# Sample state updates of a hybrid layer: four full-depth products, or two pairs of 32-token products

### What does this kernel compute?

```python
DEC_BATCH = 128; DEC_SEQ = 8        # 16 sequences of 8 tokens on each core
# GDN: one 128x128 state per sequence and head
S = S * gl_i[..., None, None] + jnp.einsum('bhcd,bhce->bhde', kd_i, v_new)
# SSM: one 64x128 state per sequence and head
chunk_states = jnp.einsum('nbhjs,nbhjp->nbhps', Bc * jnp.exp(a_last - Acum)[..., None], xdt)
h = h * al[..., None, None] + st
```

### Which lines change?

The operand has 512 columns: block j (of 4) holds the head's row of every token whose sequence is j modulo 4, and zero elsewhere. A product contracts over 32 tokens (four sequences) alone and takes the same 512 columns. Two such products, on neighbouring groups of 32 partitions, go into banks 0 and 2 one after the other; VectorE then reads eight sequences from the two banks. The pair of banks is one buffer. The operands have two buffers.

```diff
-    PSU = Ring([PB_[0][:, :], PB_[2][:, :]])
+    PSU = Ring([(PB_[0][:, :], PB_[2][:, :])])
-    SXZ = M.take("sxz", 2048)
+    SXZ = [M.take("sxz%d" % i, 512) for i in range(2)]
-    BZ = M.take("bz", 2048)
+    BZ = [M.take("bz%d" % i, 512) for i in range(2)]
...
         def su(h, s4):
-            b = bank(PSU, 'su', h, s4)
+            bs = bank(PSU, 'su', h, s4)
             pe.wait_ge(*C.at('sxz', h))
             pe.wait_ge(*C.at('skt', h // 4))
-            put(pe.matmul(b, tl(SKT, h), tl(SXZ, s4, 512), start=True, stop=True), 'su', h, s4)
+            for i in (0, 1):
+                r = slice(64 * s4 + 32 * i, 64 * s4 + 32 * i + 32)
+                ins = pe.matmul(bs[i], SKT[r, h * 128:(h + 1) * 128], SXZ[h % 2][r, :], start=True, stop=True)
+            put(ins, 'su', h, s4)
...
         def shu(b_, s4):
-            put(pe.matmul(b, tl(SXW, b_), tl(BZ, s4, 512), start=True, stop=True), 'shu', b_, s4)
+            for i in (0, 1):
+                r = slice(64 * s4 + 32 * i, 64 * s4 + 32 * i + 32)
+                ins = pe.matmul(bs[i], SXW[r, b_ * 128:(b_ + 1) * 128], BZ[g][r, :], start=True, stop=True)
+            put(ins, 'shu', b_, s4)
...
         def su(h, s4):          # on VectorE; shu in the same way
             dve.wait_ge(*C.at('ps', 'su', h, s4))
-            for i in range(4):
-                s = 4 * s4 + i
-                stt(st3[:, s, :], st3[:, s, :], EGLS3[:, s, h:h + 1], tl(PSU.of('su', h, s4), i), ALU.mult, ALU.add,
-                    *(('su', h, s4) if i == 3 else ('su_', h, s)))
+            for i in range(8):
+                s = 8 * s4 + i
+                stt(st3[:, s, :], st3[:, s, :], EGLS3[:, s, h:h + 1], tl(PSU.of('su', h, s4)[i // 4], i % 4), ALU.mult, ALU.add,
+                    *(('su', h, s4) if i == 7 else ('su_', h, s)))
...
         def sxz(h):             # on GpSimd; bz in the same way
             pool.wait_ge(*C.at('sxk', h))
-            if h > 0:
-                pool.wait_ge(*C.at('ps', 'su', h - 1, 3))
+            if h >= 2:
+                pool.wait_ge(*C.at('ps', 'su', h - 2, 1))
...
-            done(pool.tensor_tensor(v3(SXZ, 16), SXK[h % 2].unsqueeze(1).to_broadcast([128, 16, 128]), rm, ALU.mult), 'sxz', h)
+            done(pool.tensor_tensor(v3(SXZ[h % 2], 4), SXK[h % 2].unsqueeze(1).to_broadcast([128, 4, 128]), rm4, ALU.mult), 'sxz', h)
```

More of the change, by code:

```diff
@@ L812, in plan_sample_gdn @@
         p.add(P, ('so', h), 0.5, r, w)
-        p.add(L, ('sxz', h), 3.6, r, [(A, ('sxk', h))] + ([(P, ('su', h - 1, 3))] if h else [(P, ('y', 12, 15))]))
-        for s4 in range(4):
+        p.add(L, ('sxz', h), 1.2, r, [(A, ('sxk', h))] + ([(P, ('su', h - 2, 1))] if h >= 2 else [(P, ('y', 12, 15))]))
+        for s4 in range(2):
             w = [(L, ('sxz', h)), (A, ('skt', 1)), (P, ('sks', h, 3))]
-            if h == 0 and s4 < 2:
+            if h == 0 and s4 == 0:
                 w += DFREE
-            p.add(P, ('su', h, s4), 0.9, r, w, 'U', (V, ('su', h, s4)))
-            p.add(V, ('su', h, s4), 1.15, r, [(P, ('su', h, s4))])
-        p.add(S, ('sts', h), 0.4, r, [(V, ('su', h, 3))])
+            p.add(P, ('su', h, s4), 1.2, r, w, 'U', (V, ('su', h, s4)))
+            p.add(V, ('su', h, s4), 2.7, r, [(P, ('su', h, s4))])
+        p.add(S, ('sts', h), 0.4, r, [(V, ('su', h, 1))])
         p.add('dma', ('sts', h), 5.0, r, [(S, ('sts', h), 1.0)])
@@ L837, in plan_sample_gdn @@
         p.add('dma', ('wo', q), 20.0, r + 50, [(L, ('wo', q), 1.0)])
-    p.add(S, ('mixg',), 0.6, r + 50, [(S, ('smix', 1), 2.5), (P, ('su', 7, 3)), (P, ('str', 1))])
+    p.add(S, ('mixg',), 0.6, r + 50, [(S, ('smix', 1), 2.5), (P, ('su', 7, 1)), (P, ('str', 1))])
     p.add('dma', ('mixg',), 11.0, r + 50, [(S, ('mixg',), 1.0)])
@@ L876, in plan_sample_ssm @@
         p.add(V, ('smd', g), 1.3, r + 2, [(A, ('smx', 2 * g + 1)), (A, ('smx', 2 * g)), (V, ('scb',))])
-        p.add(L, ('bz', g), 3.6, r, [(A, ('sbt',)), (S, ('ssl',), 9.3)] + ([(P, ('shu', 3, 3))] if g else []))
+        p.add(L, ('bz', g), 1.2, r, [(A, ('sbt',)), (S, ('ssl',), 9.3)])
     for b in range(8):
@@ L892, in plan_sample_ssm @@
             p.add(P, ('syo', b, s4), 0.9, r, w)
+            if s4 % 2 == 0:
+                continue
             w = [(L, ('bz', g)), (V, ('sxt', g)), (A, ('alp',)), (P, ('sht', b, s4))]
-            if b == 0 and s4 < 2:
+            if k == 1:
                 w += DFREE
-            p.add(P, ('shu', b, s4), 0.9, r, w, 'U', (V, ('shu', b, s4)))
-            p.add(V, ('shu', b, s4), 1.15, r, [(P, ('shu', b, s4))])
+            p.add(P, ('shu', b, s4 // 2), 1.2, r, w, 'U', (V, ('shu', b, s4 // 2)))
+            p.add(V, ('shu', b, s4 // 2), 2.7, r, [(P, ('shu', b, s4 // 2))])
         p.add(A, ('syo', b), 0.3, r, [(P, ('syo', b, 3)), (S, ('ssl',))])
-        p.add(S, ('hns', b), 0.4, r, [(V, ('shu', b, 3))])
+        p.add(S, ('hns', b), 0.4, r, [(V, ('shu', b, 1))])
         p.add('dma', ('hns', b), 5.0, r, [(S, ('hns', b), 1.0)])
@@ L923, in make_order @@
 def make_order():
-    p = Plan({'D': 3, 'R': 3, 'U': 2})
+    p = Plan({'D': 3, 'R': 3, 'U': 1})
     plan_start(p)
@@ L1212, in build @@
     MS['s'] = S_.take("ms_s", 128)
+    RM4 = S_.take("rm4", 4)
     TMPA = Region(rbm_at, 21504).take("cw_rows", 2 * 2048 + 512 + 256)
@@ L1257, in build @@
     M = Region(CV_AT, 8 * NOUT * 2)
-    SXZ = M.take("sxz", 2048)
+    SXZ = [M.take("sxz%d" % i, 512) for i in range(2)]
+    M.at += 4096
     SRH, SXB, SXK = ([M.take("%s%d" % (n, i), 128) for i in (0, 1)] for n in ("srh", "sxb", "sxk"))
@@ L1782, in shu @@
             g = b_ // 4
-            b = bank(PSU, 'shu', b_, s4)
+            bs = bank(PSU, 'shu', b_, s4)
             pe.wait_ge(*C.at('sxw', g))
             pe.wait_ge(*C.at('bz', g))
-            put(pe.matmul(b, tl(SXW, b_), tl(BZ, s4, 512), start=True, stop=True), 'shu', b_, s4)
+            for i in (0, 1):
+                r = slice(64 * s4 + 32 * i, 64 * s4 + 32 * i + 32)
+                ins = pe.matmul(bs[i], SXW[r, b_ * 128:(b_ + 1) * 128], BZ[g][r, :], start=True, stop=True)
+            put(ins, 'shu', b_, s4)
         def syt(g):
@@ L1813, in pe_prog @@
                      sym=sym)
-        dense_last = [None] * 3
+        dense_last = None
         for name, *arg in ORDER['pe']:
-            if name in ('so', 'su', 'shu') and PSU.n == 0 and PSU.held[0] is None:
+            if name in ('so', 'su', 'shu') and dense_last is None:
                 dense_last = PSD.held
-                PSU.held = [dense_last[0], dense_last[2]]
+            if name in ('su', 'shu') and PSU.held[0] is None:
+                pe.wait_ge(*C.at(*dense_last[0]))
+                pe.wait_ge(*C.at(*dense_last[2]))
             steps[name](*arg)
-        PS8.held = [PSU.held[0], ('ssm', 1), PSU.held[1], *PSR.held, ('syo', 6), ('syo', 7)]
+        PS8.held = [PSU.held[0], ('ssm', 1), PSU.held[0], *PSR.held, ('syo', 6), ('syo', 7)]
         pe.wait_ge(*C.at('mixt_g'))
@@ L2999, in shu @@
             dve.wait_ge(*C.at('ps', 'shu', b, s4))
[L3000 to L3003, removed]
+            for i in range(8):
+                s = 8 * s4 + i
+                stt(hn[:, s, :], hn[:, s, :], ALP3[:, b, s:s + 1], tl(PSU.of('shu', b, s4)[i // 4], i % 4), ALU.mult, ALU.add,
+                    *(('shu', b, s4) if i == 7 else ('shu_', b, s)))
         def sy(g):
@@ L3038, in dve_prog @@
             steps[name](*arg)
-        dve.wait_ge(*C.at('ps', 'shu', 7, 3))
+        dve.wait_ge(*C.at('ps', 'shu', 7, 1))
         def xn2(ot):
@@ L3146, in pool_prog @@
         done(select(RM, ('rm1',), [[8, 16]], ALU.is_ge, 0.0, 7, -1), 'rm')
+        for i in range(1, 4):
+            pool.wait_ge(*C.at(*(('rm4', i - 1) if i > 1 else ('rm',))))
+            done(pool.tensor_tensor(RM4, RM[:, 0:4] if i == 1 else RM4, tl(RM, i, 4), ALU.add), 'rm4', i)
         for ty in ('p', 's'):
@@ L3164, in pool_prog @@
         weights(2)
-        rm = RM.unsqueeze(2).to_broadcast([128, 16, 128])
+        rm4 = RM4.unsqueeze(2).to_broadcast([128, 4, 128])
         def w(k):
@@ L3229, in bz @@
             pool.wait_ge(*C.at('sbt'))
-            if g == 1:
-                pool.wait_ge(*C.at('ps', 'shu', 3, 3))
-            done(pool.tensor_tensor(v3(BZ, 16), tl(SBT, g).unsqueeze(1).to_broadcast([128, 16, 128]), rm, ALU.mult), 'bz', g)
+            done(pool.tensor_tensor(v3(BZ[g], 4), tl(SBT, g).unsqueeze(1).to_broadcast([128, 4, 128]), rm4, ALU.mult), 'bz', g)
         def wo(q4):
@@ L3595, in mixg @@
             sp.wait_ge(*C.at('smix_g', 1))
-            sp.wait_ge(*C.at('ps', 'su', 7, 3))
+            sp.wait_ge(*C.at('ps', 'su', 7, 1))
             sp.wait_ge(*C.at('ps', 'str', 1))
```

### Where does the old version spend its time?

One profiled execution on the slowest core, in us unless ns is written; L12 is line 12 of the kernel. 1 busy time (PEld: TensorE's weight loads), 2 busy tenths in 40 slices (PEclk: granted clock), 3 DMA queues, 4 the chain that ended last, 5 costly groups with the idle time before them and its releaser, 6 DMA issues.

```text
span 2718.7 us, 55438 instructions; the slowest of 8 cores (2685.6 to 2718.7 us)
## 1 busy us (share of the span) xinstructions
PE 2504.5 (92%) x18335; PEld 1665.1 (61%) x18459; DVE 1468.1 (54%) x3057; ACT 936.2 (34%) x2428; POOL 396.0 (15%) x338
## 2 busy tenths in 40 slices
PE   5778889999998979999887999999999999999997
PEld 4557777877876767777675545454445445444543
DVE  5766787778776648778556325413431442244135
ACT  5763566666664535545322103000000000000004
POOL 2111211211211111201221000110111101101102
PEclk8998999999998989999778999999999999999999
DMA  9744544545544476544678956674486368546733
GB/s 230 162 63 77 97 78 63 100 80 92 88 88 65 51 73 79 68 57 75 180 220 215 201 106 98 78 87 48 54 93 78 35 75 94 61 49 78 87 38 140
DMA packets 568017, 258.21 MB, mean 95 GB/s; under 512 B 406809, under 2 KB 538805, under 8 KB 564026
## 3 DMA queue, kind: packets, MB, share of 16 engines
q0 software_dynamic: 307152, 105.00, 35.9%
q1 hardware_dynamic: 260446, 148.60, 23.1%
q10 hardware_dynamic: 144, 1.05, 0.1%
HBM read 306.74 MB, written 52.86 MB: 132 GB/s over the span
## 4 chain that ended last, share of the span: by engine, by line
PE 78%; DVE 8%; DMA 6%; issue 4%; SPq 2%; ACT 2%; POOL 1%; DVEq 0%; ACTq 0%; POOLq 0%
PE pb L1870 13%; PE pb L1874 13%; PE pb L1883 12%; PE pb L1433 11%; PE pb L1849 5%; PE pb L1467 4%; PE pb L1378 3%; DMA w<-w_in 3%; PE pb L1372 2%; PE pb L1388 2%; SPq L3283 2%; DVE t L2433 1%; PE pb L1732 1%; PE pb L1592 1%; PE pb L1586 1%
## 5 line engine op out<-in xcount | busy, mean ns | idle before, releaser
L1433 PE MATMUL pb<-hT,w 128*128 128x348 bf16 (+1 forms) x2976 | 500.1, 316 | 18.8 <-DMA w<-w_in 5.9
L2433 DVE TENSOR_TENSOR fft<-sil,pb 128x512 bf16<-128x512 f32 x132 | 73.2, 555 | 606.9 <-PE pb L1874 606.9
L1433 PEld LDWEIGHTS pb<-hT,w 128*128 128x128 bf16 x2976 | 290.7, 99 | 160.5 <-issue 22.7
L2407 ACT ACTIVATE sil<-pb 128x512 f32<-128x512 f32 x132 | 64.8, 491 | 928.9 <-PE pb L1870 928.9
L1874 PE MATMUL pb<-h2t,wu 128*128 128x512 bf16 (+1 forms) x2069 | 362.5, 325 | 2.3
L1870 PE MATMUL pb<-h2t,wg 128*128 128x512 bf16 (+1 forms) x2077 | 361.7, 325 | 2.0 <-issue 0.2
L1883 PE MATMUL pb<-wd,fft 128*128 128x512 bf16 x1551 | 342.3, 379 | 2.7 <-DVE x L2433 1.0
L2433 DVE TENSOR_TENSOR x<-x,pb 128x512 f32<-128x512 f32 x396 | 269.8, 687 | 70.4 <-PE pb L1883 70.1
L1870 PEld LDWEIGHTS pb<-h2t,wg 128*128 128x128 bf16 x2112 | 179.7, 98 | 169.0 <-issue 1.3
L1874 PEld LDWEIGHTS pb<-h2t,wu 128*128 128x128 bf16 x2112 | 178.9, 98 | 166.1
L1883 PEld LDWEIGHTS pb<-wd,fft 128*128 128x128 bf16 x1584 | 154.5, 98 | 185.7 <-issue 1.9
(11 more groups left out here) (400 smaller groups left out, 3725.3 us busy)
## 6 DMA issues: line engine op xcount, KB each, us to landing
w<-w_in POOLq DMA_DIRECT2D x52, 512.0 KB, 8.6
wg<-w_gate POOLq DMA_DIRECT2D x44, 512.0 KB, 7.2
wu<-w_up POOLq DMA_DIRECT2D x44, 512.0 KB, 10.3
wd<-w_down POOLq DMA_DIRECT2D x11, 2048.0 KB, 21.0
xs<-xin SPq DMA_DIRECT2D x17, 1024.0 KB, 8.4
xs<-xin SPq DMA_DIRECT2D x36, 256.0 KB, 4.0
y<-yb SPq DMA_DIRECT2D x9, 1024.0 KB, 4.1
gbc<-GRd SPq DMA_DIRECT2D x32, 256.0 KB, 4.4
```

Source lines behind the costliest of these rows:

```text
L1433: ins = pe.matmul(b[:, 0:n + 4], W3[:, kc, :], hT3[:, kc, t0:t0 + n + 4], start=(kc == 0), stop=(kc == 15))
L2407: done(act.activation(SIL[c % 2][:, 0:n], PS8.of('gate', fb, ci)[:, 0:n], AF.Silu), 'gate', fb, ci)
L2433: done(dve.tensor_tensor(out, a, b, op), *what)
```

### How long did it take before?

| what | value |
|---|---|
| median of 3 runs | 2720.86 us (2706.28 to 2730.46) |
| the profiled execution's own time | 2720.33 us |
| its span on the slowest core (core 6) | 2718.7 us (all cores: 2685.6 to 2718.7) |
| mean granted clock of TensorE, by core | 0.957 to 0.964 |
| PE busy over the span | 2504.5 us (92%) |
| DVE, ACT, POOL busy over the span | 1468.1, 936.2, 396.0 us |
| `su` products (L1732) run from, to | 1329.3 to 1443.9 us |
| `shu` products (L1786) run from, to | 1423.1 to 1520.1 us |

### Did it help?

The edit cost 1.3% of the run time.

The changed kernel takes 2748.4 us (median; 2745.9 to 2751.0) against 2720.9 us before (2706.3 to 2730.5). By these medians it is 28 us slower. The ratio on record is 1.0131, with a 95% interval of 1.0096 to 1.0165: slower by 1.3%, with the lower end just short of 1%, and outside the range of the prediction. Some executions of these kernels, of the kernel before as well, were disturbed on one half of the chip, and all times and ratios in this document are from the others or from the cores of an undisturbed half (with its disturbed execution counted in, the changed kernel's median is 2749.7 us).

What follows compares the result with a forecast made beforehand. TensorE was taken to set the pace through most of the sample stage, transfers a second limit. Wins of 6 us (SSM) and 10 us (GDN), 16 us less a quarter, left 12 us: 2709 us, range 2690 to 2732.

Steps and rivals of the forecast that it cites:

- the two products of a pair run side by side: Sample stage, TensorE: a pair on different array rows and banks costs about what one product did; taken for likely.
- 32 pairs save 32 x 0.96 = 31 us: Sample stage: TensorE work saved if each pair costs about one product, 0.96 us on the chain; not all expected to arrive.
- the one buffer takes back part of the win: SSM part: pairs wait for VectorE, 4.0 us a pair against 4.4, so 0.4 of 0.96 us is won, 6 us over 16.
- the shorter GpSimd pass frees little: Operand making on GpSimd, 3.7 us before: shortening it gains little, as products waited only 0.3 us for it.
- The quarter taken off for full DMA engines: Of 16 us won, a quarter is lost as earlier stores and loads meet full DMA engines; 12 us left.
- The strongest case against the forecast: Pairs run one after the other, one buffer makes each wait (5.0 us against 4.4), pauses lower TensorE's clock: 2750 us; slower by over 1%: 0.08.

### Why was the prediction wrong?

The main cause: update products over 32 tokens do not hold TensorE's granted clock up as those over 128 did. From 1330 to 1530 us it was 0.53 to 0.54 on all cores, where it had been 0.83 to 0.91, and the rest of TensorE's work there slowed down with it: on the chain of waits four small products took 1.51 us in place of 0.79, four transposes 0.95 in place of 0.44. With the depth alone put back the changed kernel took 2707 and 2716 us in place of 2748 (its states are then sums over four sequences, so this is a probe and not a kernel to use). With the depth alone cut in the kernel before, the results staying right, it took 2796 in place of 2713. With the update products cut to 16 of their 512 columns the changed kernel took 2713 us at a clock of 0.56, no less than the kernel before: at full depth they pay for themselves in clock.

- **That the two products of a pair run side by side was right.** A pair took 1.13 us at full clock, two full-depth products in its place 1.96. At half clock a pair took 2.08 us, and 3.78 us with both products on the same 32 rows. Against 32-token products issued one by one the changed kernel was 48 us faster (2796 to 2748).
- **The failed step is the sum "32 pairs save 32 x 0.96 = 31 us".** It took all durations from rows at a granted clock of 1.00 and put the effect of the cut on the clock at nothing, for the pairs and for the rest of the path. A pair cost 2.01 us at 0.50, so the products' busy time fell by 16 us, not 31, and the four largest groups that the change doesn't touch grew by 44 us, among them the small products on the SSM states from 32.3 to 56.8 and transposes from 21.4 to 32.9. All of TensorE's busy time up to the output projection grew by 39 us, and its idle time shrank by 8: 31 us lost.
- **That the one buffer takes back part of the win was a term of 4.0 us a pair:** 0.96 us for the pair, then VectorE's reading, then two handovers. The trace has 2.09 + 2.17 + 0.35 and a small gap, 4.7 us, where pairs follow each other. VectorE's part was forecast as 2.74 us, eight times the mean of records that overlap, and was 2.17; the pair at half clock outweighs that. The buffer is not the cause: with it and with full-depth products the kernel took 2707 and 2716 us.
- **That the shorter GpSimd pass frees little was right** as far as can be seen: at full depth the kernel took 2707 and 2716 us with it and 2713 without it.
- **The quarter taken off for full DMA engines had no object.** The stage slowed down, the DMA share in 1440 to 1480 us fell from 0.98 to 0.79, and TensorE's wait of 14.2 us for a load of states was gone.
- **The strongest case against the forecast named 2750 us, close to the 2748 that came, for reasons that were mostly wrong.** It had pairs one after the other, the one buffer as a cost of its own, and a clock that falls in the pauses. The clock did fall, but the pairs ran together, the buffer cost nothing that can be seen, and the clock was 0.50 in a stretch of 20 us without a pause in TensorE's busy time. That its number fits is luck.

"TensorE: Matmul & The Clock Gate" of the Trainium skill, Part 1, has the clock set by how busy TensorE has been. The idle half of that agrees with the trace of the kernel before (1480 to 1500 us, after a wait for a load: busy 8.18 of 20 us, clock 0.50). The other half doesn't carry over to this stage, and here the measurement decides: from 1440 to 1460 us TensorE was busy 20.00 of 20 us in both kernels, at a clock of 1.00 before and 0.50 after. The same page of the Trainium skill, in "Why this matters for your kernels", says that a product over 32 rows takes as long as one over 128 and that the gain lies in running several at once. The traces agree: at full clock a lone product over 32 rows took 1.09 us, one over 128 rows 1.02 to 1.10, and the pair 1.13.

What stays open: with two full-depth products ahead of each pair the clock was 0.75 to 0.82 in 1330 to 1530 us, and the time 2769 to 2787 us. From 1440 to 1560 us it stood at 0.56 to 0.63 in all but one step of 20 us, though the full-depth products were as many as in the kernel that has them alone, where it was 0.74 to 0.84 in the last 70 us ahead of the output projection. So the pairs do take something from it or dilute it; which, no run tells. Why the rows in use count for the clock, zero or not, is shown by no run either. Nor was it tried whether the pairs would pay beside other work that holds the clock up.

### What carries over to other kernels?

Price a change of TensorE's work at both of its clocks, and ask what in the stage holds the present one: here it was the very products that the change made cheaper. Before products are cut in depth or packed, look for small transposes and narrow products around them, which slow down if the clock falls (here to about half their rate). Run the cut alone once and read the granted clock of the stage, whatever the busy share says. A run with the products all but removed shows what making them cheaper can bring, at the clock that is granted without them; here it was nothing.

### What did the runs show of the hardware?

- A busy TensorE isn't a fast one. With the same list of other work, the clock in 1330 to 1530 us, by core, was 0.80 to 0.91 with 64 update products over 128 rows, 0.51 to 0.55 with 64 over 64 rows, and over 32 rows 0.53 to 0.54 side by side, 0.50 to 0.53 one after the other and 0.52 to 0.59 twice over. With 16 of the 512 columns, over 128 rows, it was 0.55 to 0.61.
- The products are the same numbers in the kernel before and in the one with only their depth cut: each column had 8 rows that aren't zero by construction, the rest being zero rows that add nothing. Those zero rows were worth 83 us (2796 against 2713).
- Two f32 products of 512 columns on neighbouring groups of 32 rows took 1.13 us at full clock and 2.08 at half; on the same 32 rows 3.78 at half. Products issued one behind the other ran together even where the kernel made no pair of them, 2.08 us for two against 2.07 for one.
- More work can take less time: full depth, with its products one after the other, took 2707 and 2716 us against 2748 for the pairs. And a second full-depth product ahead of each pair cost nothing that can be measured (ratio 1.0231 against 1.0277 with one, overlapping intervals), as it raised the clock in 1330 to 1530 us from 0.53 to 0.75 on the slowest core.
